# Result stores ahead of the moves of u, weight slabs in two transfers, and other reorderings in a convolutional decoder layer

### Which function is being tuned?

```python
def layer(x, hist_a, hist_b, ...):
    h = rmsnorm(x, g_mix)
    z = einsum('btd,dc->btc', h, w_in)              # 1024 -> 5*512
    b_gate, c_gate, v, glu_val, glu_gate = split(z, 5)
    conv_a, new_a = causal_dwconv(c_gate * v, hist_a, conv_a_w)     # width 3
    y_a = b_gate * conv_a
    u_b = glu_val * sigmoid(glu_gate)
    conv_b, new_b = causal_dwconv(u_b, hist_b, conv_b_w)            # width 31
    y_b = silu(layernorm(conv_b + conv_b_bias))
    x = x + einsum('btc,cd->btd', concatenate([y_a, y_b]), w_out)
    h2 = rmsnorm(x, g_ffn)
    f = silu(h2 @ w_gate) * (h2 @ w_up)             # 1024 -> 2816
    x = x + f @ w_down
    return x, new_a, new_b
# one layer, then a final rmsnorm of x; float32; new_a and new_b are outputs
# prompt (8, 2048, 1024), samples (128, 8, 1024)
```

### What does the change do?

- Group 0's six result stores are issued before any move of u.
- The two state stores of a j (the last prompt columns and the new sample columns) become one, and go from SyncE's to GpSimd's queue, behind the second C/V slab.
- Every slab comes by two transfers, and TensorE waits for the second only ahead of the part that reads it. Slab 1 no longer waits for x.
- The first feed-forward slab of each group goes to a buffer of its own (`head`, in two rows of yfT that the convolution weights held), loaded once the convolution no longer reads it.
- Group 0's second and third blocks of x are each requested only after the block before is in.
- The column sums after the output and last down projections come two units later, and their scalings are spread otherwise; the last down projection takes two weight slabs over all blocks first.

```diff
+END_UNITS = [(dc, bi) for dc in range(2) for bi in range(NB)] + [(dc, bi) for bi in range(NB) for dc in range(2, 8)]
+SPLIT = {8: 1024, 11: 768}
...
+        head = yfT[:, 8:10, :].rearrange("r c t -> r (c t)")[:, 0:2048]
...
                 for kc in range(kcs):
+                    if n is not None and kc * mw * 128 == SPLIT[kcs]:
+                        w.wait_ge(*after("slab_hi", n))
                     w.wait_ge(*after(*ready(bi, kc)))
...
-                        if dc == 2 and bi:
+                        if dc == 4 and bi:
                             stat(g, "n2", bi - 1)
...
-                        if bi and dc >= 4:
-                            for kc in range(2 * (dc - 4), 2 * (dc - 3)):
-                                apply_h(g, "n2", bi - 1, kc)
+                        if bi == 1 and dc >= 6:
+                            apply_h(g, "n2", 0, dc - 6)
+                        if bi == 2 and dc < 3:
+                            apply_h(g, "n2", 0, 2 * dc + 2)
+                            apply_h(g, "n2", 0, 2 * dc + 3)
+                for kc in range(8):
+                    apply_h(g, "n2", 1, kc)
...
+            for dc, bi in END_UNITS:
+                add_down(NG - 1, 1, dc, bi)
...
+                if bi == 2 and dc >= 6:
+                    for n in range(2 * (dc - 6), 2 * (dc - 5)):
+                        apply_out(NG - 1, 1, n)
+            for n in range(4, 8):
+                apply_out(NG - 1, 1, n)
...
-                e.dma_start(out=wsl[:, n % NSLOT, 0:cols], in_=src).then_inc(sem[name], hit(name, ("slab_in", n), by=16))
+                half = SPLIT[8 if kind == "w8" else 11]
+                e.dma_start(out=wsl[:, n % NSLOT, 0:half], in_=src[:, 0:half]).then_inc(sem[name], hit(name, ("slab_in", n), by=16))
+                name = "slab_hi%d" % (n % NSLOT)
+                e.dma_start(out=wsl[:, n % NSLOT, half:cols], in_=src[:, half:cols]).then_inc(sem[name], hit(name, ("slab_hi", n), by=16))
...
+            def store_u_state(g, j):
+                N, S = GROUPS[g][1:3]
+                u = cbT[:, j, 0:P * (N + S)].rearrange("c (p n) -> c p n", p=P).bitcast(F32)
+                for bi in range(NB):
+                    w.wait_ge(*after("u", g, j, bi))
+                name = "us_st%d" % j
+                e.dma_start(out=us_o.rearrange("c (j p n) -> c j p n", j=4, p=P)[:, j], in_=u[:, :, N - HIST:N + S]).then_inc(
+                    sem[name], hit(name, ("us_st", j), by=16))
...
+            load_slab(1)
             for i in range(4):
                 w.wait_ge(*after("x_in", 0, i))
-            for n in range(1, NSLOT):
+            for n in range(2, NSLOT):
                 load_slab(n)
...
+                        for cj in range(4):
+                            store_u_state(g, cj)
                         load_history(g, 3)
+                for q in range(2):
+                    w.wait_ge(*after("conv", g, 3, q))
+                e.dma_start(out=head, in_=w8_d[14]).then_inc(sem["head_in%d" % g], hit("head_in%d" % g, ("head_in", g), by=16))
...
+                    elif bi:
+                        w.wait_ge(*after("x_in", 0, x_load(0, bi - 1, 7)))
...
-                if S:
-                    u = cbT[:, j, 0:P * W].rearrange("c (p n) -> c p n", n=W).bitcast(F32)
-                    name = "nbp_out%d" % j
-                    e.dma_start(out=nbp_o.rearrange("c (j p n) -> c j p n", j=4, p=P)[:, j], in_=u[:, :, N - HIST:N]).then_inc(
-                        sem[name], hit(name, ("nbp_out", j), by=16))
-                    name = "us_st%d" % j
-                    e.dma_start(out=us_o.rearrange("c (j p x) -> c j p x", j=4, p=P)[:, j], in_=u[:, :, N:W]).then_inc(
-                        sem[name], hit(name, ("us_st", g, j), by=16))
...
+                if g:
+                    for bi in range(NB):
+                        for h in range(2):
+                            w.wait_ge(*after("o", g - 1, bi, 4 * h + 3))
+                            store_block(e, g - 1, bi, 4 * h, 4 * h + 4, "y_out%d_%d" % (bi, h), ("y_out", g - 1, bi, h))
                 for j in range(4):
-                    for bi, h in [[(0, 0), (0, 1), (1, 0), (1, 1)], [(2, 0)], [(2, 1)], []][j] if g else []:
-                        w.wait_ge(*after("o", g - 1, bi, 4 * h + 3))
-                        store_block(e, g - 1, bi, 4 * h, 4 * h + 4, "y_out%d_%d" % (bi, h), ("y_out", g - 1, bi, h))
                     move_u(g, j)
```

More of the change, by code:

```diff
@@ L60 @@
     for _hf in range(2):
-        SLABS += [("w8", 14 + _hf * 11 + c, 2048) for c in range(11)]
+        SLABS += [("w8", 14 + _hf * 11 + c, 2048) for c in range(1 - _hf, 11)]
         SLABS += [("wd", _hf * 8 + dc, 1408) for dc in range(8 if (_g, _hf) != (NG - 1, 1) else NSLOT)]
-PER_G = 14 + 2 * 19
+PER_G = 14 + 2 * 19 - 1
 def slab_glu(g, j):
@@ L82, in slab_ffn @@
 def slab_ffn(g, hf, c):
-    return g * PER_G + 14 + hf * 19 + c
+    return g * PER_G + 13 + hf * 19 + c
 def slab_down(g, hf, dc):
-    return g * PER_G + 14 + hf * 19 + 11 + dc
+    return g * PER_G + 13 + hf * 19 + 11 + dc
 NTOK = SEQ + NSEQ_S * TS
@@ L162 @@
     + ["par_in", "wc_in", "mask_in", "hist_a_in", "hist_b_out", "nap_out", "nas_out"]
-    + ["nbp_out%d" % j for j in range(4)]
     + ["slab_in%d" % i for i in range(NSLOT)]
+    + ["slab_hi%d" % i for i in range(NSLOT)]
+    + ["head_in%d" % g for g in range(NG)]
     + ["end_in%d" % i for i in range(4)]
@@ L191, in build_nc @@
     nbh_o = dt_out("nbh_out", [NSEQ_S, (KB - 1 - TS) * GW])
-    us_o = dt_out("us_out", [128, 4 * NSEQ_S * TS])
+    us_o = dt_out("us_out", [128, 4 * P * (HIST + NEW)])
     nas_o = dt_out("nas_out", [128, 4 * (KA - 1) * NSEQ_S])
-    nbp_o = dt_out("nbp_out", [128, 4 * 32])
     nap_o = dt_out("nap_out", [128, 4 * 2])
@@ L318, in unit @@
                 n0, n1 = GROUPS[g][3][bi]
-                w.wait_ge(*after("slab_in", n))
+                if n is None:
+                    w.wait_ge(*after("head_in", g))
+                    weights = head
+                else:
+                    w.wait_ge(*after("slab_in", n))
+                    weights = wsl[:, n % NSLOT, :]
                 k = bank((name, *key, bi), (freed_by, *key, bi))
                 for kc in range(kcs):
+                    if n is not None and kc * mw * 128 == SPLIT[kcs]:
+                        w.wait_ge(*after("slab_hi", n))
                     w.wait_ge(*after(*ready(bi, kc)))
-                    mm = e.matmul(ps[:, k, 0:n1 - n0], wsl[:, n % NSLOT, (kc * mw + m) * 128:(kc * mw + m + 1) * 128],
+                    mm = e.matmul(ps[:, k, 0:n1 - n0], weights[:, (kc * mw + m) * 128:(kc * mw + m + 1) * 128],
                                   src(bi, kc), start=(kc == 0), stop=(kc == kcs - 1))
@@ L356, in end_unit @@
                 for kc in range(11):
+                    if dc < NSLOT and kc * 128 == SPLIT[11]:
+                        w.wait_ge(*after("slab_hi", slab_down(NG - 1, 1, dc)))
                     w.wait_ge(*after("f", NG - 1, 1, kc, bi))
@@ L413, in pe_program @@
                     for i, (c, bi) in enumerate(ffn_units(hf)):
-                        unit(slab_ffn(g, hf, c), 0, 8, hs, g, "fg", (g, hf, c), bi, "silu", h2)
+                        n = None if (hf, c) == (0, 0) else slab_ffn(g, hf, c)
+                        unit(n, 0, 8, hs, g, "fg", (g, hf, c), bi, "silu", h2)
                         if hf == 0 and i == 1:
                             stat(g, "n2", NB - 1)
-                        unit(slab_ffn(g, hf, c), 1, 8, hs, g, "fu", (g, hf, c), bi, "f", h2, free=(bi == NB - 1))
+                        unit(n, 1, 8, hs, g, "fu", (g, hf, c), bi, "f", h2, free=(n is not None and bi == NB - 1))
                     f = lambda bi, kc: ("f", g, hf, kc, bi)
@@ L426, in pe_program @@
                             stat(g + 1, "n1", (dc - 2) // 2, 4 * (dc % 2), 4 * (dc % 2) + 3)
[L427 to L431, removed]
+            for dc, bi in END_UNITS:
+                end_unit(dc, bi)
+                if bi and dc == 4:
+                    stat(NG - 1, "fin", bi - 1)
             stat(NG - 1, "fin", NB - 1)
@@ L589, in act_program @@
                     for dc in range(8):
-                        if bi and dc == 3:
+                        if bi and dc == 5:
                             root(g, "n2", bi - 1, bcr)
@@ L618, in act_program @@
                         root(g + 1, "n1", dc // 2 - 2, bcr)
[L619 to L623, removed]
+            for dc, bi in END_UNITS:
+                if bi and dc == 5:
+                    root(NG - 1, "fin", bi - 1, bcf)
+                square(NG - 1, "fin", dc, bi)
             root(NG - 1, "fin", NB - 1, bcf)
@@ L888, in dve_program @@
                                 apply_h(g + 1, "n1", dc // 2 - 2, kc)
[L889 to L894, removed]
+            for dc, bi in END_UNITS:
+                add_down(NG - 1, 1, dc, bi)
+                if bi == 1 and dc >= 6 or bi == 2 and 2 <= dc < 5:
```

(30 more changed lines are left out.)

### What does the profiler show before the change?

How to read it: one execution, slowest core, us unless ns; L and a number is a source line. 1 busy time by engine, 2 the same in 40 slices (tenths; PEclk the granted TensorE clock), 3 DMA queues, 4 the chain that set the end, 5 groups by cost and what they waited for, 6 DMA issues and landing times.

```text
span 882.1 us, 14157 instructions; the slowest of 8 cores (873.4 to 882.1 us)
## 1 busy us (share of the span) xinstructions
PE 824.4 (93%) x4920; PEld 814.4 (92%) x4920; DVE 377.2 (43%) x689; ACT 242.8 (28%) x491; POOL 133.5 (15%) x187
## 2 busy tenths in 40 slices
PE   3899998999999999999999649998899999999996
PEld 2799998999999999999999649998899999999995
DVE  2257788741112222222378437687521222222236
ACT  3522256331110011113553103365211100111232
POOL 1000003600000000001530100015200010000233
PEclk9999999999999999999999959999999999999998
DMA  8548695336433544339545955741564346444424
GB/s 229 197 138 248 129 275 152 107 96 189 136 98 100 161 143 144 109 101 271 165 144 155 320 155 132 242 150 37 156 190 144 100 132 188 138 142 129 141 103 174
DMA packets 38260, 138.02 MB, mean 156 GB/s; under 512 B 8096, under 2 KB 18720, under 8 KB 29088
## 3 DMA queue, kind: packets, MB, share of 16 engines
q0 software_dynamic: 17520, 99.88, 37.5%
q1 hardware_dynamic: 20384, 36.71, 15.0%
q10 hardware_dynamic: 288, 0.52, 0.2%
HBM read 118.88 MB, written 10.03 MB: 146 GB/s over the span
## 4 chain that ended last, share of the span: by engine, by line
PE 78%; DMA 9%; DVE 4%; issue 3%; SPq 3%; ACT 2%; POOL 1%; DVEq 0%; POOLq 0%; ACTq 0%
PE ps L323 67%; PE ps L342 6%; DMA wsl<-w 4%; PE ps L358 3%; DMA yT<-X 3%; DMA xin<-xT 1%; SPq L1073 1%; DVE X L779 1%; PE ps L313 1%; DMA hT<-wd 1%; DVE hT L640 1%; DVE X L647 1%; SPq L1065 1%; DVE tmp L762 1%; ACT sq L467 1%
## 5 line engine op out<-in xcount | busy, mean ns | idle before, releaser
L323 PE MATMUL ps<-hT,wsl 128*128 128x384 f32 (+1 forms) x3072 | 515.1, 328 | 11.0 <-DMA wsl<-w 10.1
L323 PEld LDWEIGHTS ps<-hT,wsl 128*128 128x128 f32 x3072 | 508.6, 189 | 15.2 <-issue 15.0
L323 PE MATMUL ps<-yfT,wsl 128*128 128x384 f32 (+1 forms) x1176 | 198.8, 328 | 1.9 <-DMA wsl<-w 1.8
L323 PEld LDWEIGHTS ps<-yfT,wsl 128*128 128x128 f32 x1176 | 195.9, 188 | 2.9 <-issue 2.8
L787 DVE TENSOR_TENSOR yfT<-ps,tmp 128x384 fp32r<-128x384 f32 (+1 forms) x132 | 70.5, 536 | 269.1 <-PE ps L323 257.9
L604 ACT ACTIVATE tmp<-ps 128x384 f32<-128x384 f32 (+1 forms) x132 | 62.4, 474 | 358.4 <-PE ps L323 358.3
L936 POOL DMA_DIRECT2D wsl<-w x71 | 38.9, 549 | 468.8 <-PE ps L323 458.0
L793 DVE TENSOR_TENSOR X<-X,ps 128x384 f32<-128x384 f32 (+1 forms) x96 | 50.5, 531 | 107.7 <-PE ps L323 82.7
L467 ACT ACTIVATE sq<-X 128x384 fp32r<-128x384 f32 (+1 forms) x96 | 46.6, 505 | 81.3 <-DVE X L793 50.5
L342 PE MATMUL ps<-cbuf,yfT 128*128 128x288 f32 (+1 forms) x216 | 38.8, 338 | 19.7 <-DVE cbuf L693 19.7
L342 PEld LDWEIGHTS ps<-cbuf,yfT 128*128 128x128 f32 x216 | 37.1, 200 | 20.3 <-issue 19.8
(11 more groups left out here) (54 smaller groups left out, 388.0 us busy)
## 6 DMA issues: line engine op xcount, KB each, us to landing
wsl<-w POOLq DMA_DIRECT2D x71, 1024.0 KB, 6.7
wsl<-wd POOLq DMA_DIRECT2D x28, 704.0 KB, 5.1
X<-xT SPq DMA_DIRECT2D x10, 768.0 KB, 13.6
xin<-xT SPq DMA_DIRECT2D x8, 768.0 KB, 15.5
yT<-X SPq DMA_DIRECT2D x6, 768.0 KB, 13.8
yT<-X SPq DMA_DIRECT2D x8, 384.0 KB, 2.4
hT<-wd POOLq DMA_DIRECT2D x4, 704.0 KB, 10.3
cbuf<-yfT SPq DMA_DIRECT2D x16, 144.0 KB, 10.6
```

What stands on the lines that cost most here:

```text
L323: mm = e.matmul(ps[:, k, 0:n1 - n0], wsl[:, n % NSLOT, (kc * mw + m) * 128:(kc * mw + m + 1) * 128], src(bi, kc), start=(kc == 0), stop=(k ...
```

### How long did it take before?

| | before |
|---|---|
| median of 3 runs | 883.25 us (883.1 to 888.28) |
| profiled execution | 883.99 us, span 882.1 us on the slowest core |
| TensorE busy | 824.4 us (93%) |
| VectorE, ScalarE, GpSimd busy | 377.2, 242.8, 133.5 us |
| TensorE's share of the chain that ended last | 78% |
| moved by DMA | 138.02 MB, mean 156 GB/s |

### What was predicted before the run?

TensorE was taken to bound the kernel, busy 824.4 of 882.1 us, so only idle time could go. Terms 11 + 5 + 4 + 2 + 1.5, about 23 us off 883.25, gave 860 us; predicted 861 us, between 851 and 872 us.

### Did it help?

The kernel now needs 1.5% less time.

The changed kernel takes 872.61 us (median of 4 runs) beside 883.64 us for the kernel before: a ratio of 0.9852, with a 95% interval from 0.9823 to 0.9882, so about 13 us less. The profiled execution took 873.32 us. Lines of its page (slowest core): span, busy times of the engines, and the shares of the chain that ended last.

What follows compares the result with a forecast made beforehand.

Steps and rivals of the forecast that it cites:

- the stall: TensorE's 19.7 us wait ahead of group 1's convolution: with result stores issued first, the convolution comes some 11 us earlier.
- Slabs and sums at the feed-forward part: Head slab takes slab waits of 2.8 and 2.3 us; later sums take about 4 of the 5.0 us.
- Start: At the start slab 1 comes sooner, but the second block's squares wait: 2 us of the 6.8 us credited.
- End: At the kernel's end, fewer scalings stand before the last residual add: 1.5 us saved.
- The pair of transfers: Two transfers per slab add GpSimd issues of 0.55 us each to an engine busy for 15%: no effect.

### Why was the prediction right in direction and too high in size?

Forecast were about 22 us less; the measured ratio of 0.9852 is 13 us less than 883.6 us. No term made up for another: none of the gains that were added up came out larger than forecast.

**Main cause: the state stores had held SyncE's queue, and the change took them off it.** With the two state stores of each j merged and moved to GpSimd's queue, and nothing else changed, the kernel before took 873.99 us, a ratio of 0.9908 (0.9885 to 0.9931): 8 of the 13 us. In the kernel before, two state stores took 4.11 and 5.48 us to issue, the result store between them took 3.96 us, and the last result store went out 37.1 us after the first (507.83 less 470.76):

```profile
470.76 7.95 SPq L919 DMA_DIRECT2D yT<-X  x4
...
493.51 3.96 SPq L919 DMA_DIRECT2D yT<-X  x1
```

TensorE waited 17.1 to 19.7 us on every core for the convolution whose weights overwrite that result. With the state stores moved alone that result store took 0.64 us to issue, the last one went out 23.9 us after the first, and the wait is 8.8 to 10.7 us. The run merges the state stores, moves them and issues them later; which of the three does it is not shown. The Trainium skill ("Trainium Kernel Development and Optimization", Key Constraints) says that issuing from several engines concurrently "only saves the sequencer's issue time", as all these transfers run on the same 16 DMA engines. This trace agrees: the windows from 475 to 500 and from 500 to 520 us moved 292 and 286 GB/s before, and 306 and 275 GB/s with the state stores moved alone, and it was the issue time that was saved.

**What the prediction had wrong on the stall: it looked for the gain in the order of the stores.** It read the two issue times rightly, and the last result store did leave by about 490 us, as forecast. But it counted the state stores only as leaving the path beside that. With the order of before put back in the changed kernel, the result stores between the moves of u, it took 867.03 us, not slower. Order and queue are two cures for one hold, and the order adds nothing that can be measured after the queue: with both on the kernel before, the ratio was 0.9899. The order alone was not tried on the kernel before. Nearest to it is the changed kernel with the merged state stores back on SyncE's queue: it took 870.92 us, and 121.6 us from GLU to output projection of group 1 (128.0 us before, 119.8 us in the changed kernel), so there the order keeps most of the gain.

**The size of this term: 11 us forecast, 8.2 us found.** GLU to output projection of group 1 fell from 128.0 to 119.8 us in the changed kernel's profile, and to between 116.3 and 121.6 us in the six other kernels that were run. The wait itself shrank by more, from a median of 17.7 to 6.8 us, and part came back in the same stretch. What ends the wait now is no result store but a load of the samples' histories on GpSimd's queue, issued at 492.87 us on the slowest core and landed 24.2 us later; and TensorE waits for a slab on seven of eight cores (1.4 to 3.5 us), where no core did before. The late landing and the waits for slabs go with the pair of transfers per slab, as told below.

**Slabs and sums at the feed-forward part: 9 us forecast, about 6 us found, nearly all in group 1.** Its output projection with the first gates and ups fell from 120.6 to 114.3 us, and stays at 113.3 to 114.3 us in every kernel that has this part, at 120.5 and 121.0 us in those that lack it. There the 2.4 us for the sums and the 2.3 us for the slab are gone; of the sums' wait 0.65 us are left after:

```profile
617.69 0.48 PE L325 MATMUL ps<-sq,ones 128*128 128x256 f32 x2 [0.65 <-POOL sq L1003]
```

In group 0 the prediction put all 2.8 us of slab waits at the start of the feed-forward part. Before, only 1.0 us of them lay there (0.41 and 0.61 us, at 177 and 181 us); the other 1.8 us lay in the output projection, which the slab with a buffer of its own does not feed. The first gates and ups of group 0 fell by 0.9 us, but the output projection, forecast to gain too, took 41.1 us instead of 38.2 us in the changed kernel's profile, and 37.2 to 38.9 us in four kernels with the same order of work there. On the slowest core it waits 5.8 us for a slab that was issued at 130.40 us and lands 20 us later, beside the residual loads and the first feed-forward slab. Whether that slab delays it was not tried. The two parts of this gain, the buffer for the first feed-forward slab and the later sums, were not separated by a run.

**Start: 2 us forecast, none found.** Slab 1 comes early, and TensorE then waits for the second block of x instead: 18.0 us of waits up to 45 us before, 18.2 us after. With x requested at once the start was 42.8 us, against 42.7 us in the changed kernel, so the late request of that block, which the prediction had counted against this term, is not what ate the gain. On the slowest core the long run of GLU matmuls even begins 3.2 us later (43.69 instead of 40.51 us) with the same sum of waits, and the clock (third number from the end) shows why. After:

```profile
20.00:30.00 10.00, 7.09 (x18) 4.53 (x18) 2.32 (x5) 1.76 (x4) 0.00 (x0) 0.91 0.96 289
30.00:40.00 10.00, 9.17 (x41) 8.83 (x42) 3.18 (x7) 5.64 (x11) 0.00 (x0) 0.75 0.68 222
```

Before, it was 1.00 in both windows. The shares of 0.09 and 0.25 that are missing from 10 us each come to 3.4 us, an estimate from these rows. This is not the change's doing every time: the slowest core of the run with the order of before put back, which starts alike, kept 1.00 up to 40 us.

**End: 1.5 us forecast, none found.** The last stage takes 52.6 us before and 52.7 us after. The adds do keep up with TensorE, but the scalings that were moved out from between them stand behind the last one: 10 of them before, 14 after. VectorE before, then after:

```profile
873.73 0.41 DVE L793 TENSOR_TENSOR X<-X,ps 128x256 f32<-128x256 f32 x1
874.06 1.27 DVE L647 SCALAR_TENSOR_TENSOR X<-X,par,bcm 128x384 f32<-128x384 f32 x2
876.45 3.26 DVE L647 SCALAR_TENSOR_TENSOR X<-X,par,bcm 128x256 f32<-128x256 f32 x8 [1.12 <-ACT bcm L490]
...
861.91 0.41 DVE L813 TENSOR_TENSOR X<-X,ps 128x256 f32<-128x256 f32 x1
862.24 6.42 DVE L667 SCALAR_TENSOR_TENSOR X<-X,par,bcm 128x384 f32<-128x384 f32 x14
```

**The pair of transfers: nothing forecast, no gain found, but other transfers land later.** With one transfer per slab the changed kernel took 868.31 us; the intervals of the two ratios overlap, so a price in time is not shown. The prediction looked at the issues on GpSimd alone. But GpSimd's queue carries 31,680 packets with the pair and 17,712 without it, for the same 100.2 MB, and the first three loads of histories in group 1 took 22.2 us to land with the pair and 15.9 us without it (the middle one of the three, median of eight cores). The other kernels agree: 19.3 to 19.5 us in three with the pair, 13.6 to 16.2 us in three with whole slabs, the kernel before among them. Nor does any core wait for a slab between GLU and output projection of group 1 in the four kernels with whole slabs.

### What carries over to other kernels?

When a queue stands between a result and what overwrites it, look at every issue on that queue: here small stores that took 4 to 5 us to issue delayed all that stood behind them, and with them on another queue a better order brought nothing more. Two cures for the same wait aren't added up; try each alone before both are counted. Where the DMA engines are full, an earlier request can shorten one wait and lengthen another, as at the start here (18.0 us of waits before, 18.2 us after), so count the sum of the waits, not the one named. And splitting a transfer is not free because its issues are cheap: look at what else lands later.

### What did the runs show of the hardware that was not expected?

A short wait of TensorE can cost more than itself. In the changed kernel it waits 5.8 us in group 0's output projection on the slowest core, and the granted clock of the windows there and behind it (third number from the end) is below 1:

```profile
140.00:150.00 10.00, 5.14 (x30) 4.82 (x28) 9.41 (x17) 5.20 (x9) 4.28 (x5) 0.88 1.00 252
150.00:160.00 10.00, 9.10 (x43) 9.12 (x44) 3.73 (x8) 4.70 (x7) 2.26 (x3) 0.78 0.15 55
160.00:180.00 20.00, 20.00 (x117) 20.00 (x116) 12.52 (x23) 9.38 (x18) 13.32 (x15) 1.00 0.25 57
```

The 72 matmuls behind the wait took 14.37 us (200 ns each), the 64 after them 11.26 us (176 ns each): 72 times the 24 ns between the two is 1.7 us on top of the 5.8 us. A mean of 0.78 lies between the two levels of 1.2 and 2.4 GHz, so the clock was at the lower one for a part of that window. It is not so after every wait of one length: in group 1 the slowest core waited 3.03 us, the clock was 0.89 from 495 to 511 us, and the next 92 matmuls took 16.21 us; core 6 of the same run waited 3.04 us at the same place, its clock stayed at 1.00, and its 92 matmuls took 14.77 us.
